# Modulation blocks of a batch added up in different rows and turned by one set of transposes

**Trace summary.** One profiled execution on the slowest core, in us unless ns is written; L12 is line 12 of the kernel. 1 busy time (PEld: TensorE's weight loads), 2 busy tenths in 40 slices (PEclk: granted clock), 3 DMA queues, 4 the chain that ended last, 5 costly groups with the idle time before them and its releaser, 6 DMA issues.

```text
span 1169.9 us, 13622 instructions
## 1 busy us (share of the span) xinstructions
PE 1097.5 (94%) x5106; PEld 525.5 (45%) x5106; DVE 387.6 (33%) x982; ACT 235.5 (20%) x521; POOL 93.5 (8%) x160
## 2 busy tenths in 40 slices
PE   5999999999999899988999989999999998799998
PEld 1455545556455533333333434455656433233334
DVE  5323143442454611111111355553746211111113
ACT  2411201433223200000000332234544000000001
POOL 0000201010100101100011110000000010001010
PEclk9999999999999999999999989999999999999999
DMA  9843837351847959999969723222039999999974
GB/s 367 354 167 144 316 121 301 144 214 83 342 171 318 412 189 421 419 421 419 420 273 418 307 93 123 102 81 82 1 133 422 419 421 420 421 419 421 417 285 152
DMA packets 46951, 326.21 MB, mean 279 GB/s; under 512 B 7694, under 2 KB 9102, under 8 KB 16689
## 3 DMA queue, kind: packets, MB, share of 16 engines
q1 hardware_dynamic: 36000, 295.95, 62.2%
q0 software_dynamic: 10896, 29.52, 6.7%
HBM read 312.97 MB, written 22.28 MB: 287 GB/s over the span
## 4 chain that ended last, share of the span: by engine, by line
PE 83%; DMA 6%; DVE 4%; SPq 4%; ACT 2%; issue 1%; DVEq 0%; ACTq 0%
PE bank L1918 21%; PE bank L1835 14%; PE bank L1936 11%; PE bank L1827 9%; PE bank L2132 7%; DMA arena<-in_moe 5%; PE bank L1746 3%; SPq L625 2%; PE bank L2054 2%; SPq L628 2%; PE bank L1871 1%; PE bank L1862 1%; DMA ring<-in_proj 1%; PE bank L2099 1%; PE bank L1986 1%
## 5 line engine op out<-in xcount | busy, mean ns | idle before, releaser
L1918 PE MATMUL bank<-arena,cT 128*64 128x512 f32 x880 | 239.1, 595 | 3.9 <-DMA arena<-in_moe 2.5
L1835 PE MATMUL bank<-ring,hT 128*128 128x512 f32 x384 | 171.8, 603 | 3.5 <-ACT hT L804 3.0
L1918 PE MATMUL bank<-ring,cT 128*64 128x512 f32 x464 | 150.3, 605 | 12.0 <-DMA ring<-in_moe 6.7
L1918 PEld LDWEIGHTS bank<-arena,cT 128*64 128x64 f32 x880 | 77.4, 137 | 121.4 <-issue 121.4
L1936 PE MATMUL bank<-arena,hT 128*64 128x512 f32 x512 | 113.4, 595 | 12.9 <-ACT hT L884 9.6
L1835 PEld LDWEIGHTS bank<-ring,hT 128*128 128x128 f32 x384 | 72.6, 193 | 90.7 <-issue 88.3
L1494 DVE TENSOR_TENSOR hT<-bank,hT 128x512 f32<-128x512 f32 x21 | 14.5, 691 | 289.6 <-PE bank L1918 289.6
L1827 PE MATMUL bank<-hT,ring 128*128 128x384 f32 x320 | 105.2, 487 | 0.0
L1918 PEld LDWEIGHTS bank<-ring,cT 128*64 128x64 f32 x464 | 47.8, 139 | 86.0 <-issue 86.0
L2132 PE MATMUL bank<-cT,ring 128*128 128x384 f32 x256 | 84.6, 486 | 0.0
L1827 PEld LDWEIGHTS bank<-hT,ring 128*128 128x128 f32 x320 | 60.2, 190 | 43.7 <-issue 4.0
(11 more groups left out here) (311 smaller groups left out, 1117.3 us busy)
## 6 DMA issues: line engine op xcount, KB each, us to landing
arena<-in_moe SPq DMA_DIRECT2D x132, 1024.0 KB, 19.2
ring<-in_proj SPq DMA_DIRECT2D x41, 2048.0 KB, 9.6
ring<-in_moe SPq DMA_DIRECT2D x60, 1024.0 KB, 18.4
y_rows<-cT POOLq DMA_DIRECT2D x12, 512.0 KB, 8.0
arena<-y_rows POOLq DMA_DIRECT2D x12, 512.0 KB, 6.4
h_rows<-hT POOLq DMA_DIRECT2D x6, 512.0 KB, 12.2
arena<-in_hyconst SPq DMA_DIRECT2D x1, 1792.0 KB, 11.9
xT<-in_x SPq DMA_DIRECT2D x1, 1536.0 KB, 8.1
```

The source lines that it names most:

```text
L1835: ins = mm(ps[:, :], src[:, k, P * i : P * i + P], w[:, k, :], start=k == 0, stop=k == KD - 1)
L1918: ins = mm(psum[kind][rows, :], mo["hS"][:, k, rows], w[side].rearrange("p (k n) -> p k n", k=KD)[:, k, :], start=k == 0, stop=k == KD - 1)
```

**Old kernel.**

| what | value |
|---|---|
| median of three runs | 1172.04 us |
| lowest, highest | 1171.7, 1175.95 us |
| span of the profiled execution | 1169.9 us |
| TensorE busy | 1097.5 us (94%) |
| VectorE busy | 387.6 us (33%) |
| ScalarE busy | 235.5 us (20%) |
| DMA, mean over the span | 279 GB/s |
| share of TensorE in the chain that ended last | 83% |
| modulation matmuls (L1746), 384 of them | 44.9 us busy |

**Computes.**

```
cond = silu(c)                      # (1024,), one for latents, one for context
m = cond @ w_mod[l] + b_mod[l]      # (6 * 1024,): shift, scale, gate, twice
h = rms_norm(x, norm_g) * (1 + m[scale]) + m[shift]
x = x + m[gate] * sublayer(h)
...
```

**Modification.** Blocks are gathered into five batches (4, 6, 10, 2 and 2 blocks). `condT` gets 18 more zero columns in front, so that a block can take a window of 32 columns in which the two conditions stand at columns 2·place: its result then lies in its own two rows of each row group, and zeros in the others. VectorE copies the first block of a batch from PSUM to `ada` and adds each further one to it; only behind the last block of a batch are four transposes done. Two reductions, one addition of the bias and one forming of the gain then serve the whole batch. The two late blocks of a layer add up in one PSUM bank, which ScalarE copies once. The prefetch of the expert weights into the first late block's slot waits for that bank, which is full behind the second block.

```diff
+BATCHES = [MODS[0:4], MODS[4:10], MODS[10:20], *LATE_MODS]
+COND_AT = 2 * (MOST - 1)
...
-        if step[0] == "mod":
-            waiting.append(("adt", *step[1:]))
+        if step[0] == "mod" and step == BATCHES[BATCH_OF[step][0]][-1]:
+            waiting.append(("adt", BATCH_OF[step][0]))
...
-        condT = sb("condT", [P, KD, BLK])
+        condT = sb("condT", [P, KD, COND_AT + BLK])
...
 # ScalarE
-            def modulation(layer, b):
-                if mods_done[0] >= 2:
-                    full(act, "adt", *MOD_ALL[mods_done[0] - 2])
-                full(act, "ada", layer, b)
-                nc.scalar.activation(ada[:, mods_done[0] % 2, :], bank("ada", layer, b)[:, :], ACT.Copy).then_inc(free_of("ada", layer, b), 1)
-                mods_done[0] += 1
...
-                for step in LATE_MODS[layer]:
-                    modulation(*step[1:])
+                late = LATE_MODS[layer]
+                full(act, *ada_group(late[0]))
+                nc.scalar.activation(ada[:, BATCHES.index(late) % 2, :], bank(*ada_group(late[0]))[:, :], ACT.Copy).then_inc(free_of(*ada_group(late[0])), 1)
...
 # VectorE
             def modulation(layer, b):
-                full(dve, "adt", layer, b)
...
+                n, place = BATCH_OF["mod", layer, b]
+                rows = ada[:, n % 2, :]
+                full(dve, "ada", layer, b)
+                if place == 0:
+                    V.tensor_copy(rows, bank("ada", layer, b)[:, :]).then_inc(free_of("ada", layer, b), 1)
                 else:
-                    biased.then_inc(mod_ready, 1)
+                    freed(dve, "ada", *BATCHES[n][place - 1][1:])
+                    V.tensor_tensor(rows, rows, bank("ada", layer, b)[:, :], ALU.add).then_inc(free_of("ada", layer, b), 1)
+
+            def turned(n):
+                full(dve, "adt", n)
...
+                for s in range(2):
+                    ins = V.tensor_reduce(now[:, :, s].rearrange("p (b m) -> p b m", m=4), ps.rearrange("p m g (b s) -> p b m s g", s=2)[:, :, :, s, :],
+                                          AX_X, ALU.add)
+                ins.then_inc(free_of("adt", n), 1)
+                freed(dve, "adt", n)
+                b_mod = pr("b_mod")[:, 4 * first : 4 * (first + count)]
+                ins = V.tensor_tensor(now, now, b_mod.unsqueeze(2).to_broadcast([P, 4 * count, 2]), ALU.add)
...
+                ins.then_inc(mod_ready, 1)
...
 # TensorE
+                opens, closes = not late or place == 0, not late or step == BATCHES[n][-1]
+                first = COND_AT - 2 * place
                 for k in range(KD):
                     rows = slice(BLK * (k % 4), BLK * (k % 4) + BLK)
-                    ins = mm(ps[rows, :], condT[:, k, :], w[:, k, :], start=k < 4, stop=k >= 4)
-                ins.then_inc(full_of("ada", layer, b), 1)
+                    ins = mm(ps[rows, :], condT[:, k, first : first + BLK], w[:, k, :], start=opens and k < 4, stop=closes and k >= 4)
+                if closes:
+                    ins.then_inc(full_of(*group), 1)
...
-            def turn_modulation(layer, b):
-                n = MOD_ALL.index((layer, b))
-                freed(pe, "ada", layer, b)
-                ps = open_bank("adt", layer, b)
+            def turn_modulation(n):
+                for step in BATCHES[n]:
+                    freed(pe, *ada_group(step))
+                ps = open_bank("adt", n)
                 for m in range(4):
                     ins = nc.tensor.transpose(ps[:, P * m : P * m + P], ada[:, n % 2, P * m : P * m + P], ident)
```

More of the change, by code:

```diff
@@ L108, with ada_group @@
 LATE_MODS = [MODS[20:22], MODS[22:]]
+BATCHES = [MODS[0:4], MODS[4:10], MODS[10:20], *LATE_MODS]
+BATCH_OF = {step: (n, place) for n, batch in enumerate(BATCHES) for place, step in enumerate(batch)}
+MOST = max(map(len, BATCHES))
+def ada_group(step):
+    late = [batch for batch in LATE_MODS if step in batch]
+    return ("ada", *(late[0][0] if late else step)[1:])
+COND_AT = 2 * (MOST - 1)
 def turns_later(steps):
@@ L272, in groups_of @@
         "dft": [(g, s) for s in range(len(SIGNAL_DFT)) for g in ("Ur", "Ui")], "inv": [("inv", ch) for ch in range(4)],
-        "adt": [("adt", *step[1:])], "rope": [], "sums": [], "lambda": [], "shift_logits": [],
+        "adt": [step], "rope": [], "sums": [], "lambda": [], "shift_logits": [],
         "shift_sum": [("shift_sum", u), ("delta", u, 0), ("delta", u, 1)],
@@ L293, in plan_banks @@
             banks.take("ht", layer, i, 1)
-        for n, step in enumerate(LATE_MODS[layer]):
-            banks.take("ada", *step[1:], bank=(GATE_BANK, UP_BANK)[n])
+        banks.take(*ada_group(LATE_MODS[layer][0]), bank=GATE_BANK)
         banks.take("cum", layer, bank=HIDT_BANK)
-        for n, step in enumerate(LATE_MODS[layer]):
-            banks.take("adt", *step[1:], bank=DOWN_BANK + n)
+        banks.take("adt", BATCHES.index(LATE_MODS[layer]), bank=DOWN_BANK)
         banks.take("slots", layer, bank=SPARE_BANK)
@@ L328, in trunk_kernel @@
         lnt = sb("lnt", [P, T])
-        arena_cols = 25096
+        arena_cols = 24952
         arena = sb("arena", [P, arena_cols])
@@ L371, in trunk_kernel @@
                     ("idx", (COLS,)), ("idx1", (1,)), ("to", (COLS,)), ("to1", (1,)), ("pos", (4, NT)), ("first", (NPAIR + 1,)),
-                    ("since", (2, NT)), ("key", (2, NT)), ("e4", (NT, NG)), ("pick", (NT, P))]) | {"rk": lnt[:, :], "put": rs[:, :].rearrange("p (i n) -> p i n", i=NT), "scat": lnt[:, :]}
+                    ("since", (2, NT)), ("key", (2, NT)), ("e4", (NT, NG))]) | {"rk": lnt[:, :], "put": rs[:, :].rearrange("p (i n) -> p i n", i=NT), "scat": lnt[:, :]}
         h_flat, c_flat = (t[:, :, :].rearrange("p k t -> p (k t)") for t in (hT, cT))
@@ L380, in trunk_kernel @@
                      ("in_tile", (2 * NT, 2 * COLS)), ("put1", (NT, P))], c_flat, KD * T)
+        mo["pick"] = mo["put1"]
         mo |= carve([("X", (D,)), ("hS", (KD, P)), ("Y", (D,))], c_flat, KD * T)
@@ L456, in residual @@
                 freed(eng, "yt", layer, k)
-        MOD_ALL = [entry[1:] for entry in MODS]
         def mods_needed(layer, which):
-            return MOD_ALL.index((layer, MOD_FIRST - 1 if which == 0 else 5 * D // HALF - 1)) + 1
+            return BATCH_OF["mod", layer, MOD_FIRST - 1 if which == 0 else 5 * D // HALF - 1][0] + 1
         def keeps(u):
@@ L557, in last_group @@
             if name[0] == "mod":
-                return ("ada", name[1], name[2])
+                return ada_group(name)
             if name[0] == "even":
@@ L842, in head_sums @@
                 nc.scalar.activation(rs[:, :], lnt[:, :], ACT.Exp, scale=-0.5).then_inc(head_rs, 1)
-            mods_done = [0]
-            def modulation(layer, b):
-                if mods_done[0] >= 2:
-                    full(act, "adt", *MOD_ALL[mods_done[0] - 2])
-                full(act, "ada", layer, b)
-                nc.scalar.activation(ada[:, mods_done[0] % 2, :], bank("ada", layer, b)[:, :], ACT.Copy).then_inc(free_of("ada", layer, b), 1)
-                mods_done[0] += 1
             def experts(layer):
@@ L986, in _ @@
             act.wait_ge(zeroed, 1)
-            nc.scalar.activation(condT[:, :, 0:2], pr("cond").rearrange("p (k s) -> p k s", s=2), ACT.Silu).then_inc(cond_ready, 1)
+            nc.scalar.activation(condT[:, :, COND_AT : COND_AT + 2], pr("cond").rearrange("p (k s) -> p k s", s=2), ACT.Silu).then_inc(cond_ready, 1)
             act.wait_ge(consts_in, 16)
@@ L1004, in _ @@
                     shift_copies(0)
-                elif kind == "mod":
-                    modulation(*step[1:])
                 elif kind == "G":
@@ L1100, in modulation @@
             def modulation(layer, b):
-                full(dve, "adt", layer, b)
[L1103 to L1117, removed]
-                else:
-                    biased.then_inc(mod_ready, 1)
@@ L1120, in modulation @@
-                dve.wait_ge(mod_ready, MOD_ALL.index((layer, b)) + 1)
+                n, place = BATCH_OF["mod", layer, b]
[3 more added lines that the diff above has]
+                    V.tensor_copy(rows, bank("ada", layer, b)[:, :]).then_inc(free_of("ada", layer, b), 1)
+                else:
+                    freed(dve, "ada", *BATCHES[n][place - 1][1:])
+                    V.tensor_tensor(rows, rows, bank("ada", layer, b)[:, :], ALU.add).then_inc(free_of("ada", layer, b), 1)
@@ new lines, in turned @@
+            def turned(n):
+                full(dve, "adt", n)
+                first, count = MODS.index(BATCHES[n][0]), len(BATCHES[n])
+                flat = lambda t: t.rearrange("p l n s -> p (l n) s")
+                now = flat(mod[:, :, :, :])[:, 4 * first : 4 * (first + count), :]
+                ps = bank("adt", n)[:, :].rearrange("p (m g q) -> p m g q", m=4, g=4)[:, :, :, 0 : 2 * count]
+                for s in range(2):
[5 more added lines that the diff above has]
+                ins = V.tensor_tensor(now, now, b_mod.unsqueeze(2).to_broadcast([P, 4 * count, 2]), ALU.add)
```

(43 more changed lines are left out.)

**Forecast.** The prediction took TensorE to bound the first 400 us: 9 us removed, less 1 at the first batch and 1 for VectorE's additions, makes 7, rounded up to 7.5. It forecast 1164.5 us, range 1160.5 to 1170.

**Effect.** About level: a run takes 0.4% less time than it did.

The changed kernel takes 1167.92 us (median of six runs, 1167.43 to 1168.81) against 1172.64 us for the kernel before (six runs, 1171.7 to 1175.95): a ratio of 0.996, with a 95% interval from 0.9948 to 0.9972. That is 4.7 us less. The prediction was 1164.5 us; the measured time lies in its range, and the gain is 63% of the one predicted (4.7 of 7.5 us). As ratios, 0.9936 was forecast and 0.996 measured: a gain of 0.4%, which falls in the class "within 0.5%", to which the prediction gave 0.24, and not in the one it held likelier.

A forecast was written before the change was run, and what follows sets the result against it.

The forecast's parts named there:

- the one it held likelier: Whole kernel: the class of a time faster by over 0.5%, given a chance of 0.72.
- about 9 us: TensorE's chain, first 400 us: 7.9 us of transposes plus 1.1 us of copies and additions removed.
- TensorE bounds the kernel in the first 400 us: First 400 us: waits run from matmul to matmul, with one 13 us weight transfer between; transposes hold 9.6 us, 2.4%.
- Later transfers are released by TensorE's progress and move with it: After the early work: later weight transfers come sooner with TensorE, so the expert stages and layer 1 shift whole.
- The first batch is ready only about 0.8 us sooner, so about 1 us is lost: First projection: TensorE arrives 1.5 to 2 us sooner, its input only about 0.8, giving back about 1 us.
- Another 1 us for additions that VectorE puts before work of the recurrence: Recurrence: VectorE, working in order, does additions ahead of recurrence work, giving back another 1 us.
- Each of ten blocks in the recurrence could delay VectorE's next step by 1.2 us, 12 us in all: Recurrence, strongest way to a slower time: VectorE waits for blocks' matmuls, 12 us against 9 removed, 1175 us.
- The two late sets run beside routing and bring nothing: Beside routing: the two transpose sets saved there were forecast to gain 0 us.
- a sum of 7 that it rounded up: Whole kernel: 9 less 1 less 1 is 7 us gained, rounded up to 7.5 because VectorE has room.

**Why the prediction was right in its direction and too high in its size.**

**The main cause.** The change removes about 9 us from TensorE's chain, but two other limits, the weight transfers and VectorE, stood just behind TensorE. At the first output projection of layer 0 it is 2.6 us ahead (296.6 in place of 299.2 us from the first normalisation). The largest loss, 3.5 us, lies behind the last g projection: 4.2 us of transposes and copies are gone there, and the stretch to the first output projection shrinks only from 31.5 to 30.8 us. Its modulation blocks and the output weights, 2 MB each, have to come through the three slots of the ring, and they now set the pace: two waits of 0.9 and 1.5 us for blocks and one of 0.6 us for the output weights, none of which existed before. With half the bytes in the transfers of the six blocks of that stretch it took 28.7 us, while the kernel without the change, given the same halved transfers, still took 31.5; the gain at the first output projection rose to 5.1 us. Of what is then still missing from 9 us, the trace shows 0.9 us there in waits for VectorE (states of the recurrence, and the additions ahead of the last transposes) and 1.4 us for VectorE's states at 258 us; the rest is spread over the first batch and pieces of a few tenths. Whole kernels agree that little is left: with the arena moved so that its transfer rate is that of the kernel before, the changed kernel takes 1169.63 us against 1172.48, 2.9 us less (interval 1.2 to 4.0, from the ratio 0.9966 to 0.999).

**"TensorE bounds the kernel in the first 400 us": right, but with no margin.** The chain showed TensorE from 295 to 327 us with no transfer in it. It did not show that the transfers in the same stretch ended just before they were needed, so that only 0.7 of the 4.2 us taken from TensorE there came through.

**"Later transfers are released by TensorE's progress and move with it": this step failed.** It holds for a single transfer: the one on the chain at 174 us (13.06 us) moved with TensorE and takes 13.31 us. It is not true of a run of them. A block's matmuls take 1.85 us; its 2 MB take about 5 us at 420 GB/s, an estimate from the rate in the expert stages. Six blocks close together live off three slots and are paced by the stream; work taken from TensorE in that stretch hardly shortens it.

**"The first batch is ready only about 0.8 us sooner, so about 1 us is lost": still less came of it.** The first projection came 0.2 us sooner on average over three profiles without the change and four with it and this order of additions (23.8 and 23.6 us from the first normalisation). The single profiles spread over 1 us, so the difference of 0.6 us is not resolved.

**"Another 1 us for additions that VectorE puts before work of the recurrence": right in size, 1.4 us in one wait, and in its reason for less than half of it.** It is the wait for the states at 258 us. One addition stands ahead of the states and makes them 0.6 us later. The other 0.8 us is again a margin that was used up: in the kernel before, TensorE reached that point behind two more sets of transposes, just when the states were done.

**"Each of ten blocks in the recurrence could delay VectorE's next step by 1.2 us, 12 us in all": it did not come.** In the recurrence one such place is on the chain, with 0.6 us. Where VectorE's additions stand does matter, in another way: with every addition one step later the kernel took 1176.81 us, 8.9 us more than the changed one, with 6.0 us of waits of the transposes and 4.0 us of waits of other matmuls for additions that stood behind VectorE's longer work.

**"The two late sets run beside routing and bring nothing": in the profiles they brought a loss in layer 0.** With four transposes fewer, in a stretch where TensorE mostly waits for the routing (1.48 us of matmuls in 4 us, in place of 1.92 with the four put back), the granted clock fell from full (2.4 GHz) to half (1.2 GHz) ahead of the 48 matmuls that gather the first tile. They took 7.2 to 8.3 us in the four profiled kernels with four transposes there, and 5.6 us in the three that have the eight of the kernel before; with eight put back in the changed kernel they took 5.60 again, with the clock at 1.00 throughout. The Trainium skill (page "TensorE: Matmul & The Clock Gate", section "What's actually happening") says that the clock gate has these two levels, 1.2 and 2.4 GHz, and is set by how busy the engine has been of late. The trace agrees with 0.50 from 392 to 396 us with four transposes and 1.00 with eight. In the one profile with the four put back the experts of layer 0 are 3.4 us ahead of the changed kernel; in whole kernels this brought 0.8 us (1167.08 against 1167.92), which the intervals don't separate from nothing.

**What the prediction did not have: the placement, and this was luck.** To make room for 18 more columns of condT the arena moves by 576 bytes. With that alone, and all 24 sets of transposes, the kernel took 1170.89 us against 1172.65, 1.8 us less (interval 0.4 to 4.2). Moving the changed kernel's arena 64 bytes further cost 1.7 us. So 4.7 us is made up of about 2.9 from the work removed and about 1.8 that come with faster weight transfers in the expert stages; the split rests on medians whose intervals overlap. The prediction's 7.5 us, a sum of 7 that it rounded up on the ground that VectorE has room, is to be compared with the 2.9. Without the placement the time, 1169.63 us, would have lain just inside the upper end of the range, 1170. Even with it the gain is 0.4%, in the class "within 0.5%" that the prediction held the less likely.

**What stays open.** The profiles place TensorE at the experts of layer 0 no earlier with the change than before (374.7 and 374.3 us from the first normalisation, the lower clock included), while the timed runs give the removed work 2.9 us. Single profiles end up to 2 us from their kernel's median. Executions in which the clock did not fall are no full answer: the six timed runs of the changed kernel all have a mean granted clock of 0.985 to 0.987, its profiled one 0.987, against a median of 0.990 in the kernel before, and the fall in layer 0 alone makes up such a distance (0.17, 0.50 and 0.19 short in three slices of 4 us are 3.4 us, or 0.003 of the span, an estimate). For the kernel with the arena moved, the profiled execution (1171.48 us, clock 0.984) is at the slow end of its twelve (1167.33 to 1173.15 us, clock 0.983 to 0.993), so there the profile shows less than the median has. The kernel with the late sets turned twice has a median clock of 0.988, and its profiled execution, with 0.991, is the fastest of its six; its 3.4 us in layer 0 are from the best case. The gap of 2 to 3 us is not settled. That VectorE is the next limit is read from traces and was not tested by taking its work away. With the transfers of the six blocks halved in both kernels, the whole kernels differed by 4.2 us, not by the 8 to 9 expected; how much of a lead at the first output projection reaches the end is not shown.

**What to carry to other kernels.**

Before work is taken from the engine on the chain, ask for the second limit in the same stretch: how long the transfers of that stretch take from the moment their first slot is free, and how long the other engine's chain is; the smaller margin, where it is less than the work removed, caps the gain in that stretch. In this kernel 0.7 of 4.2 us came through. Where the removed work filled a gap in which TensorE waits, look at the granted clock of what follows. And if a change moves a large buffer, time the move by itself: here it was more than a third of the gain at the medians.

**What the runs showed of the hardware.**

The rate of the long weight transfers into SBUF went with where the arena, which holds six of their nine slots, starts. By the declared widths the arena starts at byte 112,424 of a partition before, 113,000 after the change and 113,064 with the changed kernel's arena 64 bytes further on, which leaves 40, 104 and 40 of 128. From 1020 to 1090 us the three profiled kernels with 40 (the kernel before, the same with six transfers halved, and the one with the arena further on) showed 420 to 421 GB/s. The five with 104 (the changed kernel, three variants of it and the kernel before with the new placement alone) showed 424 to 425. The Trainium skill (page "DMA: Bandwidth & Descriptors", section "How a descriptor splits into AXI transactions") says that the first transaction of a descriptor that does not start at a multiple of 256 bytes begins at the boundary below, and that the bytes fetched ahead of the start still cost. That alone does not sort the rates here: the starts leave 40, 104 and 168 of 256, none of them zero, and the middle one has the higher rate. In this case the measurement decides: the remainder of 128 sorts the eight profiles, at 1% of the rate, but three starts are too few to tell this from another rule.
